# Two-block network on one core: reordering the ends of the SSM and attention stages, a two-step weight split, and two reordered pieces elsewhere

## The chip, the cores and the metric

The kernel runs on one core of one Trainium2 chip. The metric is the device time of one execution in microseconds (us); lower is better. The core has five engines that run their own instruction streams and meet at semaphores: PE (TensorE, matrix products, with its weight loads shown as PEld), DVE (VectorE), ACT (ScalarE), POOL (GpSimd) and SP (SyncE, which issues the DMAs here). Matrix products write into PSUM, which has eight banks; everything else lives in SBUF.

## The reference, cut to what matters

Two blocks run one after the other on 256 tokens of width 1024, in float32. The first block is a Mamba-2 (SSM) layer, a gated FFN, an attention layer and a second FFN; the second block has two layers of retention mixer, cross-attention and FFN. The lines that the change touches compute this:

```python
# end of the SSM layer
y = y.reshape(bsz, seq, SSM_D_INNER) * jax.nn.silu(z.astype(jnp.float32))
yg = y.reshape(bsz, seq, SSM_N_GROUPS, SSM_D_INNER // SSM_N_GROUPS)
yg = yg * lax.rsqrt(jnp.mean(yg * yg, axis=-1, keepdims=True) + GATED_NORM_EPS)
y = yg.reshape(bsz, seq, SSM_D_INNER) * norm_w.astype(jnp.float32)
return y.astype(h.dtype) @ w_out.astype(h.dtype)
...
# end of the attention layer: 8 heads, three dilated groups each, one softmax over all three
o = jnp.einsum('gbsh,gbshd->bshd', wts, jnp.stack(outs, axis=0))
return o.reshape(bsz, seq, ATT_OUT_DIM).astype(h.dtype) @ w_o.astype(h.dtype)
...
# end of a mixer layer
return (g_a * y_a + g_b * y_b) @ w_mix_out
```

## The kernel before, in words

**Products in three parts.** A float32 product is made of three products of rounded halves: `hi*hi`, `hi*lo` and `lo*hi`. Weights arrive by DMA in one of four `raw` buffers, a *unit* of 128 x 2048 at a time. For every unit ACT rounds `raw` into `w_hi` (`split` in ACT's part, L1983), and DVE subtracts to get `w_lo` (`split` in DVE's part, L1149). `w_hi` and `w_lo` have two buffers each, so the split of unit g waits until PE has finished unit g-2. PE then issues 48 products of 128 x 256 for a unit (`body` in `units`, L619 and L620).

**The order is written out by hand.** Each engine's stream is Python code in its own function; semaphores count pieces, and a wait holds up everything behind it on its engine. A *segment* is one weight matrix: `z` (8 units) feeds the gate of the SSM layer, `ssm_out` (8 units of 16 chunks, one output tile each) its output, `att_q` the queries, `att_o` (4 units of 8 chunks, two output tiles each) the output of attention, `mix` the output of a mixer, `glu` the first matrix of a mixer.

**SSM end.** Eight groups of channels each need a root of their own mean square. ACT squares a group (`group_square`, L2114), DVE adds its two halves (`group_halves`, L1433), PE sums over partitions (`group_sums`, L796), ACT takes roots for four groups at once (`group_std`, L2120), DVE inverts (`group_recip`, L1438), PE spreads the eight columns over partitions (`group_roots`, L809), DVE scales the group (`group_scaled`, L1447), ACT rounds it (`group_high`, L2127), POOL makes the rest (L2610), and PE uses the pieces in `groups` (L697 to L700). Batch 0 is groups 0 to 3, batch 1 groups 4 to 7. On PE, batch 0 is spread after unit 6 of `z`; batch 1 after the first eight chunks of `ssm_out` unit 1.

**Attention end.** For a head h: `att_scores` (PE, L901), `att_max` (DVE, L1642 and L1647), `att_exp` (ACT, L2299), `att_recip` (DVE, L1652), `att_norm` (ACT, L2304), `att_turn` (PE transposes, L916), `att_turned` (ACT copies, L2312), `att_out` (PE, L928), `att_high` (ACT, L2317), `att_low` (DVE, L1657). The results of one head are chunk h of the input of `att_o`; `some(u, ks)` issues the products of unit u of `att_o` for the chunks ks only (`some_chunks`, L719 to L721), so they fill the time between steps of the last heads. Heads 6 and 7 run after the last unit of `att_q`. Units 2 and 3 of `att_o` are whole units.

**The third unit of an output segment.** After `ssm_out` and `att_o` comes the residual: DVE adds a unit's bank to `x` and prepares the next norm (`residual`: L1250 and L1254, L1219, L1223). The split of unit 2 has to wait for PE's end of unit 0, and in `att_o` DVE does the residual of unit 0 first.

**Norm sums.** The first three units of a segment after a norm run on the unscaled input; one product of a ones matrix (`norm_stats`, L747) sums the squares. With `wide_tail` it stands in the second tile of unit 0, without it between the two tiles.

## Time and profile before

| what | value |
|---|---|
| median of three runs | 2155.38 us (2155.02 to 2159.3) |
| time of the profiled execution | 2155.32 us |
| span of its trace | 2153.5 us |
| PE busy | 2092.9 us, 97% |
| DVE busy | 1650.6 us, 77% |
| ACT busy | 1064.2 us, 49% |
| POOL busy | 240.1 us, 11% |
| HBM read | 358.37 MB, 167 GB/s over the span |

The profiled execution is one run; its time is 1.82 us more than the span of the trace, which begins at its first and ends at its last instruction. "Busy" counts the time in which an engine had at least one instruction running. A row of a timeline gives start, duration, engine, source line, operation, output and inputs, shape and count; a bracket at its end is the time in which the engine was idle just before, and what ended it. "issue" is written where the profile shows no releaser.

### The profile page before, as it was taken

Reading aid. Unit: us, or ns where it says so; the run is one execution under the profiler, and the core shown is the slowest. Engines: PE = TensorE matmul, PEld = TensorE weight load, DVE = VectorE, ACT = ScalarE, POOL = GpSimd, SP = SyncE. Lnnn points to the kernel's source line nnn. Section 1 sums busy time; section 2 is a strip of 40 time slices with the busy share of each in tenths; the row PEclk is TensorE's granted clock in tenths of the full one; section 3 lists DMA queues with packets and bytes.
Section 4 is the critical chain, followed back from the end, with each engine's and each line's share of the span. In section 5 each row is a group of like instructions: output and inputs, shape, how many; then the busy total and the mean of one; then the engine's idle time right before and its main releaser. Section 6 shows DMA issues by size and latency. Waiting matters only on the chain.

```text
span 2153.5 us, 40098 instructions
## 1 busy us (share of the span) xinstructions
PE 2092.9 (97%) x16388; PEld 2030.6 (94%) x16388; DVE 1650.6 (77%) x2428; ACT 1064.2 (49%) x1274; POOL 240.1 (11%) x168
## 2 busy tenths in 40 slices
PE   8999999999989999999999999999999999999998
PEld 7988999999989999988999989999988999989998
DVE  7877698778769887898976658767698985748765
ACT  6776344346755434346435444434346445345442
POOL 0001035200004520001301000100000300100110
PEclk9999999999999999999999999999999999999999
DMA  6544345354324445443544434445443444434443
GB/s 251 180 165 145 142 177 202 138 208 157 118 110 169 178 162 218 177 168 145 194 166 169 177 130 174 185 148 204 189 172 140 186 176 171 165 134 177 177 159 114
DMA packets 58281, 361.65 MB, mean 168 GB/s; under 512 B 6736, under 2 KB 9360, under 8 KB 21136
## 3 DMA queue, kind: packets, MB, share of 16 engines
q1 hardware_dynamic: 58128, 359.48, 45.5%
q8 instruction: 112, 1.84, 0.3%
q14 instruction: 41, 0.34, 0.0%
HBM read 358.37 MB, written 1.08 MB: 167 GB/s over the span
## 4 chain that ended last, share of the span: by engine, by line
PE 89%; DVE 5%; issue 3%; ACT 2%; POOL 1%; DMA 0%; SPq 0%; DVEq 0%; ACTq 0%; POOLq 0%
PE acc L620 72%; PE acc L619 7%; DVE w_lo L1149 2%; ACT w_hi L1983 1%; PE acc L719 1%; PE acc L721 1%; PE acc L720 1%; PE pA L735 1%; PE pA L974 0%; PE acc L928 0%; PE pB L998 0%; PE pA L742 0%; PE pC L780 0%; PE pB L1060 0%; PE pA L1060 0%
## 5 line engine op out<-in xcount | busy, mean ns | idle before, releaser
L620 PE MATMUL acc<-in_hi,w_hi 128*128 128x256 f32 x4656 | 1309.1, 286 | 36.4 <-issue 20.9
L620 PE MATMUL acc<-in_hi,w_lo 128*128 128x256 f32 x4656 | 1295.9, 284 | 0.0
L620 PE MATMUL acc<-in_lo,w_hi 128*128 128x256 f32 x4656 | 1234.0, 284 | 0.0
L1983 ACT CAST w_hi<-raw 128x2048 fp32r<-128x2048 f32 (+1 forms) x349 | 631.9, 1811 | 720.4 <-PE acc L620 625.3
L1149 DVE TENSOR_TENSOR w_lo<-raw,w_hi 128x2048 fp32r<-128x2048 f32 (+1 forms) x349 | 757.7, 2171 | 275.7 <-ACT w_hi L1983 274.0
L620 PEld LDWEIGHTS acc<-in_hi,w_hi 128*128 128x128 f32 x4656 | 895.7, 193 | 45.7 <-issue 30.7
L620 PEld LDWEIGHTS acc<-in_hi,w_lo 128*128 128x128 f32 x4656 | 895.1, 193 | 0.1
L620 PEld LDWEIGHTS acc<-in_lo,w_hi 128*128 128x128 f32 x4656 | 858.5, 193 | 1.6 <-issue 1.0
L2575 POOL TENSOR_TENSOR in_lo<-arena,in_hi 128x256 f32 (+2 forms) x112 | 145.2, 1297 | 1237.9 <-ACT in_hi L2435 518.9
L1774 DVE SCALAR_TENSOR_TENSOR arena<-arena,cols 128x256 f32<-128x256 f32 x480 | 200.4, 491 | 0.0
L2265 ACT CAST in_hi<-arena 128x256 f32 (+1 forms) x88 | 35.9, 408 | 185.3 <-POOL arena L2585 99.1
L2585 POOL TENSOR_TENSOR arena<-arena 128x256 f32<-128x256 f32 x44 | 82.2, 1868 | 395.3 <-ACT arena L2263 395.3
L1571 DVE SCALAR_TENSOR_TENSOR arena<-acc,cols,arena 128x255 f32<-128x255 f32 (+1 forms) x264 | 115.0, 478 | 8.6 <-DVE arena L1571 0.9
L1568 DVE TENSOR_SCALAR arena<-acc,cols 128x256 f32<-128x256 f32 x132 | 62.2, 500 | 43.0 <-PE acc L620 38.8
L619 PE MATMUL acc<-w_hi,in_hi 128*128 128x512 f32 (+1 forms) x240 | 91.0, 382 | 0.0
L619 PE MATMUL acc<-w_lo,in_hi 128*128 128x512 f32 (+1 forms) x240 | 88.1, 370 | 0.0
L619 PE MATMUL acc<-w_hi,in_lo 128*128 128x512 f32 (+1 forms) x240 | 86.1, 369 | 0.0
L619 PEld LDWEIGHTS acc<-w_hi,in_hi 128*128 128x128 f32 x240 | 45.3, 189 | 7.8 <-issue 0.5
L619 PEld LDWEIGHTS acc<-w_lo,in_hi 128*128 128x128 f32 x240 | 45.3, 189 | 7.7
L619 PEld LDWEIGHTS acc<-w_hi,in_lo 128*128 128x128 f32 x240 | 44.3, 189 | 8.0 <-issue 1.0
L719 PE MATMUL acc<-in_hi,w_hi 128*128 128x256 f32 x160 | 46.0, 287 | 3.1 <-issue 3.1
L2034 ACT CAST in_hi<-arena 128x512 fp32r<-128x512 f32 (+1 forms) x48 | 31.4, 658 | 34.8 <-DVE arena L1308 34.4
(274 smaller groups left out, 1587.7 us busy)
## 6 DMA issues: line engine op xcount, KB each, us to landing
raw<-in_wide SPq DMA_DIRECT2D x285, 1024.0 KB, 4.8
raw<-in_narrow SPq DMA_DIRECT2D x64, 704.0 KB, 3.9
arena<-cs_rows SPq DMA_DIRECT2D x16, 256.0 KB, 5.8
arena<-in_mem SPq DMA_DIRECT2D x3, 1024.0 KB, 6.9
x<-in_x SPq DMA_DIRECT2D x4, 256.0 KB, 6.3
raw<-in_wide SPq DMA_DIRECT2D x2, 512.0 KB, 6.0
tables<-in_tables SPq DMA_DIRECT2D x1, 1024.0 KB, 15.3
arena<-cs_rows SPq DMA_DIRECT2D x16, 64.0 KB, 6.0
```

The costliest lines, as they stand in the source:

```text
L619: return mm(outs[m], moving[:, c, at], w[:, k, :], start=start, stop=stop)
L620: return mm(outs[m], w[:, k, at], moving[:, c, :], start=start, stop=stop)
L719: mm(out, hi[:, k, at], in_hi[:, c, :], start=k == 0 and m == 0, stop=False)
L1149: tt(w_lo[g % 2][:, 0:n], raw[g % RAW][:, 0:n], w_hi[g % 2][:, 0:n], ALU.subtract).then_inc(lo_ready, 1)
L1568: E.mark(ts(out, bank, w(2), None, ALU.mult) if bias is None else ts(out, bank, w(2), bias, ALU.mult, ALU.add))
L1571: ins = stt(out=o, in0=bank[:, 0:T - n], scalar=w(2 - n), in1=o, op0=ALU.mult, op1=ALU.add)
L1774: ins = stt(out=cvo[:, c, :], in0=src, scalar=w, in1=cvo[:, c, :], op0=ALU.mult, op1=ALU.add)
L1983: copy(w_hi[g % 2][:, 0:n], raw[g % RAW][:, 0:n]).then_inc(hi_ready, 1)
L2034: copy(in_hi[:, slots(chunk0 + n * each, each), :], src[:, n * each:(n + 1) * each, :]).then_inc(inh_ready, 1)
L2265: copy(in_hi[:, bass.ds(u + DC, 1), :], f_h[:, r, :].unsqueeze(1)).then_inc(inh_ready, 1)
L2575: tt(in_lo[:, d, :], src(u, j), in_hi[:, d, :], ALU.subtract).then_inc(gin_ready, 1)
L2585: tt(f_h[:, j % 2, :], f_s[:, j % 2, :], f_v[:, j % 2, :], ALU.mult).then_inc(hid_ready, 1)
```

## The change

Six edits, none of which changes the computation or the number of matrix products:

1. `group_roots(0)` moves into unit 6 of `z`, behind 39 of its 48 products (`within`). DVE's `group_scaled(0)` and ACT's four `group_high` move up with it.
2. `group_roots(1)` stands right behind the last `group_sums`, ahead of the eight chunks of `ssm_out` unit 1. On ACT the table load for the root stands ahead of the square of group 7, and the weight split of `ssm_out` unit 1 stands behind that square; on DVE that split stands behind `group_recip(1)`.
3. Unit 2 of `ssm_out` and unit 2 of `att_o` are split in two halves on ACT and on DVE; PE starts such a unit at the first half and waits for the second in its middle.
4. Heads 6 and 7 of attention: scores, pieces of `att_o`, transposes and outputs are interleaved in another order on PE, and `att_high`, `att_low`, exponentials and scalings on ACT and DVE.
5. In `mix` the piece (unit 0, chunks 4 and 5) goes ahead of the piece (unit 1, chunks 0 and 1). This runs twice, once in each layer.
6. `glu` of layer 1 has its norm sum between the two tiles of unit 0.

```diff
+    stepped = {s.base + 2: n + 2 for n, s in enumerate(s for s in segs if s.name in ("ssm_out", "att_o"))}
+    def halves_of_unit(g, buf):
+        if g == segs[2].base + 2:
+            return buf[:, 0:WIDE // 2], buf[:, WIDE // 2:]
+        both = buf[:].rearrange("p (k m n) -> p k m n", k=DC, m=2)
+        return both[:, :, 0, :], both[:, :, 1, :]
...
 # PE, body of a unit
-                    if g:
+                    if g in stepped:
+                        pe.wait_ge(half_hi, stepped[g])
+                        pe.wait_ge(half_lo, stepped[g])
+                    elif g:
...
+                                if g in stepped and m * nk + k == tiles * nk // 2:
+                                    pe.wait_ge(hi_ready, g + 1)
+                                    pe.wait_ge(lo_ready, g + 1)
...
+                                if within and m == 1 and k == nk // 2:
+                                    within(j)
...
 # PE, SSM end
+                def within_second(j):
                     if j == 6:
                         group_roots(0)
-                project("z", after=second_half)
+                project("z", after=second_half, within=within_second)
...
                     group_sums(g)
+                group_roots(1)
                 groups(1, early_groups)
-                group_roots(1)
...
 # PE, attention end
+                some(0, (0, 1))
                 att_scores(6)
-                some(0, (0, 1, 2, 3))
                 att_out(5, False)
+                some(0, (2, 3))
+                att_scores(7)
+                some(0, (4,))
                 att_turn(6)
-                att_scores(7)
+                some(0, (5,))
+                some(1, (0, 1))
                 att_out(6, False)
-                some(0, (4, 5))
-                some(1, (0, 1))
+                some(1, (2,))
                 att_turn(7)
+                some(1, (3,))
                 some(0, (6,))
-                some(1, (2,))
                 att_out(7, False)
-                some(1, (3, 4))
+                some(1, (4, 5))
                 some(0, (7,))
-                some(1, (5, 6, 7))
+                some(1, (6, 7))
...
 # PE, glu and mix
-                            early=3 + 3 * l, stats=norm_stats if l else two_norm_stats, wide_tail=True)
+                            early=3 + 3 * l, stats=norm_stats if l else two_norm_stats, wide_tail=l == 0)
...
                     some(0, (0, 1, 2, 3))
+                    some(0, (4, 5))
                     some(1, (0, 1))
-                    some(0, (4, 5))
                     some(0, (6, 7))
...
 # DVE and ACT, split of a stepped unit
+                    dve.wait_ge(half_hi, stepped[g])
+                    tt(a[0], b[0], c[0], ALU.subtract).then_inc(half_lo, 1)
+                    dve.wait_ge(hi_ready, g + 1)
+                    tt(a[1], b[1], c[1], ALU.subtract).then_inc(lo_ready, 1)
...
+                    copy(a[0], b[0]).then_inc(half_hi, 1)
+                    copy(a[1], b[1]).then_inc(hi_ready, 1)
```

The first place is ACT at the SSM end, from the square of the last groups on. The names are: `w_hi<-raw` a weight split, `act_scratch` the small instruction that brings in the root's table, `small<-pB` the roots of a batch, `in_hi<-arena` the rounded groups, `arena<-arena` a square, `acc<-acc` the silu of a unit of `z`. Before:

```order
L2109 COPY arena<-pD 128x256
L2220 ACT_TABLE_LOAD
L2220 ACTIVATE acc<-acc 128x512
L2114 ACTIVATE arena<-arena 128x2x256 x2
L2127 CAST in_hi<-arena 128x512 x4
L2220 ACTIVATE acc<-acc 128x512
L2114 ACTIVATE arena<-arena 128x2x256
L1983 CAST w_hi<-raw 128x2048
L2114 ACTIVATE arena<-arena 128x2x256
L2023 ACT_TABLE_LOAD
L2023 ACTIVATE act_scratch<-cols 128x1
L2120 ACTIVATE small<-pB,cols 128x8
```

And with the change:

```order
L2143 COPY arena<-pD 128x256
L2162 CAST in_hi<-arena 128x512 x4
L2255 ACT_TABLE_LOAD
L2255 ACTIVATE acc<-acc 128x512
L2148 ACTIVATE arena<-arena 128x2x256 x3
L2255 ACTIVATE acc<-acc 128x512
L2057 ACT_TABLE_LOAD
L2057 ACTIVATE act_scratch<-cols 128x1
L2148 ACTIVATE arena<-arena 128x2x256
L2017 CAST w_hi<-raw 128x2048
L2155 ACTIVATE small<-pB,cols 128x8
```

The four rounded groups now come ahead of the silu of unit 6, the table for the roots ahead of the last square, and a weight split stands between the last square and the roots of batch 1.

The second place is DVE in the same stretch, from the halves of groups 4 and 5 (`arena<-arena 128x256 x2`) to the first steps of the residual. `arena<-pD` is the carried part of group 7, `arena<-arena,acc` its gate, `arena<-arena,cols,pA` and `pB` the scaling of batch 1. Before:

```order
L1433 TENSOR_TENSOR arena<-arena 128x256 x2
L1417 TENSOR_TENSOR arena<-pD,arena 128x256
L1420 TENSOR_TENSOR arena<-arena 128x2x128
L1427 TENSOR_TENSOR arena<-arena,acc 128x512
L1433 TENSOR_TENSOR arena<-arena 128x256
L1149 TENSOR_TENSOR w_lo<-raw,w_hi 128x2048
L1433 TENSOR_TENSOR arena<-arena 128x256
L1438 RECIPROCAL small<-small 128x8
L1447 SCALAR_TENSOR_TENSOR arena<-arena,cols,pA 128x256 x4
L1447 SCALAR_TENSOR_TENSOR arena<-arena,cols,pB 128x256 x4
L1209 MEMSET arena 128x256
L1149 TENSOR_TENSOR w_lo<-raw,w_hi 128x2048
```

And with the change:

```order
L1461 TENSOR_TENSOR arena<-arena 128x256 x2
L1445 TENSOR_TENSOR arena<-pD,arena 128x256
L1448 TENSOR_TENSOR arena<-arena 128x2x128
L1455 TENSOR_TENSOR arena<-arena,acc 128x512
L1461 TENSOR_TENSOR arena<-arena 128x256 x2
L1466 RECIPROCAL small<-small 128x8
L1177 TENSOR_TENSOR w_lo<-raw,w_hi 128x2048
L1475 SCALAR_TENSOR_TENSOR arena<-arena,cols,pA 128x256 x4
L1475 SCALAR_TENSOR_TENSOR arena<-arena,cols,pB 128x256 x4
L1237 MEMSET arena 128x256
L1172 TENSOR_TENSOR w_lo<-raw,w_hi 128x1024
L1174 TENSOR_TENSOR w_lo<-raw,w_hi 128x1024
```

The split of `ssm_out` unit 1 has moved from between the last two halves to behind the reciprocal, and the split of unit 2 is now two instructions of half the width.

The third place is ACT at the attention end, from the exponential of head 6 (128x384 and 128x768 are its two token tiles) to the transposed copies of head 7. Each `in_hi<-acc` is an `att_high`. Before:

```order
L2299 ACTIVATE arena,small<-arena,small 128x384
L2299 ACTIVATE arena,small<-arena,small 128x768
L2304 ACTIVATE arena<-arena,small 128x384
L2304 ACTIVATE arena<-arena,small 128x768
L2317 CAST in_hi<-acc 128x256
L2312 COPY arena<-acc 128x256
L2312 COPY arena<-pD 128x512
L2312 COPY arena<-acc 128x384
```

And with the change:

```order
L2335 ACTIVATE arena,small<-arena,small 128x384
L2353 CAST in_hi<-acc 128x256
L2335 ACTIVATE arena,small<-arena,small 128x768
L2340 ACTIVATE arena<-arena,small 128x384
L2340 ACTIVATE arena<-arena,small 128x768
L2348 COPY arena<-acc 128x256
L2348 COPY arena<-pD 128x512
L2348 COPY arena<-acc 128x384
```

The `att_high` of head 5 has moved from behind the scalings of head 6 to between its two exponentials; that of head 6 stands between the two scalings of head 7 in the same way.

## Rows read from the trace of the kernel before

**Rows 1.** Waits of PE, whole span: us in total, times, longest us.
```profile
PE acc L719 <- issue: 3.1, 2, 1.6
...
PE acc L916 <- DVE in_lo L1657: 2.2, 2, 1.7
```

**Rows 2.** The chain that ended last: start, duration, one unit of 48 products.
```profile
560.32 5.75 PE acc L620 x48
```

**Rows 3.** Timeline of PE at the SSM end: start, duration, and idle before.
```profile
195.77 0.59 PE L776 MATMUL pD<-arena 128*128 128x256 f32 x2
...
197.32 1.16 PE L809 MATMUL pA<-ident,small 128*128 128x128 f32 x8
...
199.12 0.36 PE L620 MATMUL acc<-in_hi,w_hi 128*128 128x256 f32 x1
...
229.89 0.36 PE L620 MATMUL acc<-in_hi,w_hi 128*128 128x256 f32 x1 [1.57 <-issue]
```

**Rows 4.** Timeline of DVE at the SSM end.
```profile
204.45 2.38 DVE L1433 TENSOR_TENSOR arena<-arena 128x256 f32<-128x256 f32 x2
...
208.37 0.69 DVE L1427 TENSOR_TENSOR arena<-arena,acc 128x512 f32<-128x512 f32 x1
...
213.21 0.20 DVE L1438 RECIPROCAL small<-small 128x8 f32<-128x8 f32 x1 [1.00 <-ACT small L2120]
218.27 1.66 DVE L1447 SCALAR_TENSOR_TENSOR arena<-arena,cols,pA 128x256 f32<-128x256 f32 x4 [4.86 <-PE pA L809]
```

**Rows 5.** Timeline of ACT at the SSM end.
```profile
201.04 2.17 ACT L2127 CAST in_hi<-arena 128x512 fp32r<-128x512 f32 x4
...
206.16 1.90 ACT L1983 CAST w_hi<-raw 128x2048 fp32r<-128x2048 f32 x1
...
209.74 1.28 ACT L2023 ACT_TABLE_LOAD   x1
211.04 0.20 ACT L2023 ACTIVATE act_scratch<-cols 128x1 f32<-128x1 f32 x1
212.91 0.27 ACT L2120 ACTIVATE small<-pB,cols 128x8 f32<-128x8 f32 x1 [1.67 <-PE pB L796]
```

**Rows 6.** Timeline of POOL at the SSM end.
```profile
201.73 7.66 POOL L2610 TENSOR_TENSOR in_lo<-arena,in_hi 128x512 fp32r<-128x512 f32 x4 [201.28 <-ACT in_hi L2127]
219.88 5.01 POOL L2610 TENSOR_TENSOR in_lo<-arena,in_hi 128x512 fp32r<-128x512 f32 x4 [10.48 <-ACT in_hi L2127]
```

**Rows 7.** Windows: length, PE, PEld, DVE, ACT, POOL busy, PEclk, DMA.
```profile
212.00:220.00 8.00, 7.01 (x45) 6.82 (x46) 2.14 (x7) 0.93 (x3) 0.12 (x1) 0.79 0.38 131
```

**Rows 8.** Timeline of PE at the attention end.
```profile
598.06 0.94 PE L901 MATMUL pA<-arena 128*128 128x128 f32 x6 [1.45 <-DVE arena L1667]
...
626.80 0.36 PE L620 MATMUL acc<-in_hi,w_hi 128*128 128x256 f32 x1 [2.45 <-ACT w_hi L1983]
```

**Rows 9.** Timeline of DVE at the attention end.
```profile
600.13 0.42 DVE L1657 TENSOR_TENSOR in_lo<-acc,in_hi 128x256 fp32r<-128x256 f32 x1
...
622.23 0.76 DVE L1254 TENSOR_TENSOR x<-acc,x 128x256 f32<-128x256 f32 x2 [0.98 <-PE acc L721]
...
624.41 2.29 DVE L1149 TENSOR_TENSOR w_lo<-raw,w_hi 128x2048 fp32r<-128x2048 f32 x1
```

**Rows 10.** Two lines by themselves: duration ns min/median/max, first and last start.
```profile
L2135 ACT CAST w_hi<-raw x1: 1047/1047/1047, 7.0 to 7.0; 128x1024 fp32r<-128x1024 f32 x1
...
L1461 DVE TENSOR_TENSOR w_lo<-raw,w_hi x2: 1218/1219/1220, 9.3 to 13.1; 128x1024 fp32r<-128x1024 f32 x2
```

**Rows 11.** Timeline of POOL at `mix` of layer 0.
```profile
1181.85 2.88 POOL L2575 TENSOR_TENSOR in_lo<-arena,in_hi 128x512 fp32r<-128x512 f32 x1 [2.88 <-ACT in_hi L2491]
```

**Rows 12.** Timelines of DVE and of PE at `glu` of layer 1.
```profile
1490.94 0.42 DVE L1239 TENSOR_TENSOR arena<-arena 128x256 f32<-128x256 f32 x1
...
1494.29 0.59 PE L747 MATMUL pA<-arena,ones 128*128 128x256 f32 x2
...
1507.67 0.36 PE L620 MATMUL acc<-in_hi,w_hi 128*128 128x256 f32 x1 [0.33 <-issue]
```

More of the change, by code:

```diff
@@ L574, in parts, with units @@
                 return [(range(each * p, each * (p + 1)), high + per * (p + 1), low, made_low + per * (p + 1)) for p in range(n)]
-            def units(name, second_half=None, after=None, needs=None, bank=None, early=None, early_at=0, stats=None, wide_tail=False):
+            def units(name, second_half=None, after=None, needs=None, bank=None, within=None, early=None, early_at=0, stats=None, wide_tail=False):
                 seg = take(name)
@@ L1147, in split @@
                 n = sizes[g]
+                if g in stepped:
+                    a, b, c = (halves_of_unit(g, v) for v in (w_lo[g % 2], raw[g % RAW], w_hi[g % 2]))
+                    dve.wait_ge(half_hi, stepped[g])
+                    tt(a[0], b[0], c[0], ALU.subtract).then_inc(half_lo, 1)
+                    dve.wait_ge(hi_ready, g + 1)
+                    tt(a[1], b[1], c[1], ALU.subtract).then_inc(lo_ready, 1)
+                    return
                 dve.wait_ge(hi_ready, u + (seg.base + 1))
@@ L1531, in mamba @@
                         ssd_inner(n - 1)
-                        if g == 6:
-                            group_scaled(0)
                         if n < GROUPS_S:
@@ L1553, in mamba @@
                             group_recip(0)
+                            group_scaled(0)
                 group_halves(6)
-                split(GROUPS_S + 1, z, GROUPS_S + 1)
                 group_halves(7)
                 group_recip(1)
+                split(GROUPS_S + 1, z, GROUPS_S + 1)
                 group_scaled(1)
@@ L1701, in attention @@
                         att_low(outs_at[j])
-                for h in (6, 7):
-                    att_max(h, 0)
-                    att_max(h, 1)
-                    att_recip(h, 0)
-                    att_recip(h, 1)
-                    if h == 6:
-                        att_low(5)
+                att_max(6, 0)
+                att_max(6, 1)
+                att_recip(6, 0)
+                att_low(5)
+                att_recip(6, 1)
+                att_max(7, 0)
+                att_max(7, 1)
+                att_recip(7, 0)
+                att_recip(7, 1)
                 att_low(6)
@@ L1982, in split @@
                     act.wait_ge(unit_done, u + (seg.base - 1))
+                if g in stepped:
+                    a, b = (halves_of_unit(g, v) for v in (w_hi[g % 2], raw[g % RAW]))
+                    copy(a[0], b[0]).then_inc(half_hi, 1)
+                    copy(a[1], b[1]).then_inc(hi_ready, 1)
+                    return
                 copy(w_hi[g % 2][:, 0:n], raw[g % RAW][:, 0:n]).then_inc(hi_ready, 1)
@@ L2116, in group_std @@
             def group_std(batch):
-                root_table()
+                if batch == 0:
+                    root_table()
                 act.wait_ge(group_mm, batch + 1)
@@ L2230, in mamba @@
                         if g == 6:
+                            for i in range(4):
+                                group_high(i)
                             gate_silu(6)
@@ L2235, in mamba @@
                         if g == 6:
-                            for i in range(4):
-                                group_high(i)
+                            group_square(6)
                     else:
@@ L2247, in mamba @@
                             group_std(0)
-                group_square(6)
+                root_table()
+                group_square(7)
                 split(GROUPS_S + 1, z, GROUPS_S + 1)
-                group_square(7)
                 group_std(1)
@@ L2363, in attention @@
                         att_high(outs_at[j])
-                for h in (6, 7):
-                    att_exp(h, 0)
-                    att_exp(h, 1)
-                    att_norm(h, 0)
-                    att_norm(h, 1)
-                    att_high(h - 1)
-                    for part in range(3):
-                        att_turned(h, part)
+                att_exp(6, 0)
+                att_high(5)
+                att_exp(6, 1)
+                att_norm(6, 0)
+                att_norm(6, 1)
+                for part in range(3):
+                    att_turned(6, part)
+                att_exp(7, 0)
+                att_exp(7, 1)
+                att_norm(7, 0)
+                att_high(6)
+                att_norm(7, 1)
+                for part in range(3):
+                    att_turned(7, part)
                 att_high(7)
```

## The prediction

> **What bounds the kernel now.** I read the page's first part, then the waits of PE, then timelines of each engine in the stretches that the diff touches, and the clock of those stretches. PE is busy for 97% of the span (the table above), so the kernel is a string of matrix products, and an edit that leaves their number alone can only win PE's idle time: 2153.5 - 2092.9 = 60.6 us in all. A unit of 48 products takes 5.75 us, 0.12 each [rows 2]. In the stretches that the change touches PE's waits are: at the SSM end 1.57 us before `ssm_out` unit 2 [rows 3] and the rest of a thin stretch from 208 to 225 in which sums, roots and pieces wait for one another; at the attention end 1.45 us before the scores of head 6 and 2.45 us before `att_o` unit 2 [rows 8], and 2.2 us before two transposes [rows 1]; in `mix` 3.1 us in two waits, one for each layer [rows 1]; in `glu` of layer 1 0.33 us before unit 3 [rows 12]. Where "issue" is named, the wait ends with a `w_lo` of DVE.
>
> The profiled execution took 2155.32 us, 1.82 more than its span; the sum is made against it. It lies 0.06 below the median of the three runs, so the prediction is for either.
>
> **Roots of batch 0 (no gain by itself, a start for the rest).** On PE the eight products move, none is added: `z` unit 7 begins when it did, 199.12 [rows 3]. They now start at 197.32, after 9 more products of the unit (1.1 us) and the state and diagonal products (195.77 to 197.32, 1.55) [rows 3], so with the change at 194.7. DVE can scale once the first half of the roots is out, 1.16 later [rows 3], and takes twice 1.66 [rows 4]: 195.9 to 199.2. And ACT's weight split for `ssm_out` unit 0 waits for the end of unit 6, which is 1.8 later than now, so it ends near 199.9. ACT then rounds the four groups in 2.17 us [rows 5], 200.0 to 202.2; after that come a table load of 1.28 [rows 5] and the silu of unit 6, until about 204.1. DVE gates group 6 in 0.69 [rows 4] and starts on the halves of groups 4 and 5 at 204.9, against 204.45 now.
>
> **Batch 1 (gain 5.0, with the next edit).** POOL's four lows start with the first rounded group at 200.7, and take 7.7 us beside a busy DVE, 5.0 otherwise [rows 6]. So they still run when DVE does those halves, and I take DVE's present speed beside them: from the start of the halves to the end of gate 7 now 204.45 to 209.06, 4.6 us, of which the two halves are 2.38 [rows 4]. That gives 209.5. What now follows is shorter. The table for the roots is loaded before, while ACT would wait. Square of group 7: 210.2. The moved weight split, 1.9 long [rows 5], is the piece that stands ahead of the roots on ACT: 212.1. The sums on PE are done by then (halves of 7 end near 210.6, sums 0.6 later). From the roots' start to the reciprocal's end 0.5, 212.91 to 213.41 now [rows 4, 5]: 212.6. Then DVE's `w_lo`, 2.2: 214.8, and the scaling starts there instead of at 218.27 [rows 4], **3.5 us earlier**. PE waits from the sums' end at about 211 to 212.6, spreads the roots (1.8), waits for `w_lo`, and runs the early chunks of unit 1 (24 products, 2.9) beside the scaling. POOL's second four lows follow the scaling at the present distance (218.27 to 219.88, then 5.01 [rows 4, 6]), end at 221.4, and set the end of units 0 and 1 as they do now. So everything behind them comes 3.5 earlier.
>
> **`ssm_out` unit 2 in two halves.** A half costs ACT 1.05 and DVE 1.22 [rows 10]. Unit 0 ends 24 products (2.9) before unit 1, so 2.3 of half split are hidden, and the 1.57 [rows 3] goes. The second half is there 1.2 later and is wanted 2.9 later. Unit 3 keeps a margin of about 0.9. SSM end: 3.5 + 1.57 = **5.0**. Bounds: if the lows did not slow DVE (0.75 less 2.38 is 1.6 of the 4.6), 6.8; if another two collide in the same way and the clock falls behind the thin stretch, as it does now between 212 and 220 (a mean of 0.79 over 8 us, that is 3.4 us at 1.2 GHz instead of 2.4 [rows 7], which cost up to 1.7), then 2.0.
>
> A rule against it: the profile has 1.28 for a table load, and the next instruction follows 0.02 us behind it [rows 5], so I take 1.28. "ScalarE: Activation LUTs" in the Trainium skill, section "What ACT_TABLE_LOAD costs", counts another 1.38 us of drain with each switch; with it the load ahead of the silu of unit 6 would hold the chain by 1.4 more, and the time would be 2146.1.
>
> **Attention end (gain 2.4).** PE comes out of the last `att_out` of the loop at 596.5. Pieces (0; 0, 1) fill the 1.45 up to 598.06. `att_out(5)` then needs the low of head 4, which ends at 600.55 [rows 9]; it waits 0.4. Pieces and the scores of head 7 stand ahead of the transposes of head 6, whose 1.74 goes: exponentials, scalings and the low of head 5 are done by 606.1, and PE arrives at 606.9. The transposes of head 7 wait for the second scaling of head 7, which on ACT now stands behind the high of head 6, and that behind `att_out(6)`: I have 612.3 + 0.4 + 0.9 = 613.6, PE there at 613.0, a wait of 0.6 against 0.5 now. So to the end of unit 0 3.7 of waits become 1.1, and 6 products more stand ahead (0.7): 1.9 earlier. Then DVE's residual of unit 0, 2.2 us (622.23 to 624.41 [rows 9]), the half split 1.22, and PE starts unit 2 with a wait of about 2.1, since only 12 products cover it instead of 18. The second half delays DVE's `w_lo` of unit 3 by nothing, but unit 3 now waits 0.3 for it, since PE starts 1.1 earlier relative to DVE. Sum 2.4. Bounds: no row shows a split with a stride (eight pieces of 128 columns here); the nearest rows are the plain half (1.05, 1.22 [rows 10]) and the plain whole (1.90 [rows 5]; 2.29 [rows 9]). I take the half. At the whole's price both halves last 2.3, unit 3 comes 2.3 later and the gain is 0.1; with no wait left over, 3.1.
>
> **`mix`, twice (gain 2.9).** Piece (0; 4, 5) needs the third low of POOL, over at 1184.73 [rows 11], and stands in a wait of 1.55 that ends with DVE's split [rows 1]: its 12 products (1.44) run free, in each layer. The last low is there before PE arrives at the chunks 6 and 7. Unit 0 ends 1.4 earlier, and its residual with it. Bounds 2.5 to 3.1.
>
> **`glu` of layer 1 (gain 0.3).** The ones product goes 16 products, 1.9 us, ahead of 1494.29; the sum that it reads is over at 1491.37 [rows 12], so it waits for nothing. Root, reciprocal and the splits of units 2 and 3 follow by over 1 us, and the 0.33 before unit 3 goes. Bounds 0 and 0.33; a loss is ruled out by the 1 us of margin.
>
> **Sum:** 5.0 + 2.4 + 2.9 + 0.3 = 10.6; 2155.3 - 10.6 = **2144.7 us**, 0.5% less. About 0.2% (4.3 us) is what a measurement here can tell from no change.
>
> **Rivals.**
> - *The root chain takes the gain back.* Behind the sums PE now has nothing until roots, reciprocal and `w_lo` are through. If that chain is 3.5 later than I have it, only the two-step unit is won: 2148.2. For it: every step waits for the one before on three engines. Against: today's chain has 4.86 of idle DVE ahead of its scaling [rows 4].
> - *The strided halves cost as much as wholes*: attention gives 0.1, 2147.0.
> - *The waits only move*: neither end wins, as the next event is late by as much; `mix` and `glu` remain, 2152.1.
> - *Slower: the clock.* PE's thin stretch begins a little earlier and has a longer single wait (211 to 212.6, then for `w_lo`). If the clock falls there and stays at 1.2 GHz through `ssm_out`, each us costs half a us; it outweighs 10.6 once it stays low for 21.2 us, and over the six whole units (34.5 us) it would give 2144.7 + 34.5 = 2179.2. Against it: now the low stretch ends after 3.4 us while PE runs on without a break [rows 7]. "TensorE: Matmul & The Clock Gate" in the Trainium skill, Part 1, has throttled as the default and activity as what releases it, which by that rule would end the stretch as the trace shows.
>
> **Chances.** Forecast, with its bounds, 0.70; root chain 0.12; strided halves 0.08; waits only move 0.06; clock 0.03; other 0.01. Range: the best ends together (6.8 + 3.1 + 3.1 + 0.3) give 2142.0; upward the chain and the strided halves alone are 2148.2 and 2147.0, and part of both 2149.5. So 2142.0 to 2149.5. Faster by over 0.2%: the first three cases, 0.90; within: 0.06 and part of the rest, 0.07; slower 0.03.
>
> **What would show it.** PE's roots of batch 0 near 194.7 within unit 6; the scaling of batch 1 near 214.8; no wait before `ssm_out` unit 2; in attention no wait of over 0.7 but one of about 2 before `att_o` unit 2; in `mix` a wait of 0.1 to 0.2 in place of 1.55. Wrong it is if `att_o`'s half splits last near 2 us, if the scaling starts after 217, or if a low clock lasts longer than 3.4 us there.

## The result, and the profile after

The changed kernel took **2141.36 us** (median of five runs, 2139.32 to 2144.02) against 2155.38 for the kernel before, a ratio of 0.9931 with a 95% interval of 0.9917 to 0.9946. Predicted were 2144.7 and 2142.0 to 2149.5: the direction is right, the first median lies 0.64 us below the range. Two more comparisons, made later with the experiments, gave 2143.86 against 2153.33 (0.9954, 0.9941 to 0.9968) and 2144.44 against 2156.05 (0.9947, 0.9934 to 0.9960). All 17 runs of the changed kernel have a mean of 2142.3, all 39 of the kernel before 2155.6: 13.3 us less.

The profiled execution took 2141.69 us, its span is 2139.8. First PE at the SSM end, in the timeline (start, duration, engine, line, operation, tiles, count, and in brackets the idle time before and what ended it); [rows 3] are the same places before:

```profile
193.87 1.05 PE L825 MATMUL pA<-ident,small 128*128 128x128 f32 x8
...
198.28 0.39 PE L631 MATMUL acc<-in_hi,w_hi 128*128 128x256 f32 x1
...
209.02 0.61 PE L812 MATMUL pB<-ones,arena 128*128 128x1 f32 x4 [0.18 <-DVE arena L1461]
210.75 1.16 PE L825 MATMUL pA<-ident,small 128*128 128x128 f32 x8 [1.13 <-DVE small L1466]
...
222.69 0.28 PE L631 MATMUL acc<-in_hi,w_hi 128*128 128x256 f32 x1
```

The roots of batch 0 stand within `z` unit 6, unit 7 starts at 198.28 (called **z7** from here; 199.12 before), the roots of batch 1 at 210.75, and `ssm_out` unit 2 follows without a wait at 222.69 (229.89 before). From z7 to unit 2 it is 24.41 us instead of 30.77. PE has the same products ahead of z7 in both kernels, in another order; the first experiment takes up the 0.84 by which z7 itself comes earlier. DVE, ACT and POOL in the same stretch ([rows 4 to 6] before):

```profile
194.96 1.65 DVE L1475 SCALAR_TENSOR_TENSOR arena<-arena,cols,pA 128x256 f32<-128x256 f32 x4 [1.35 <-PE pA L825]
...
203.77 1.85 DVE L1461 TENSOR_TENSOR arena<-arena 128x256 f32<-128x256 f32 x2
...
207.16 0.69 DVE L1455 TENSOR_TENSOR arena<-arena,acc 128x512 f32<-128x512 f32 x1
...
210.50 0.20 DVE L1466 RECIPROCAL small<-small 128x8 f32<-128x8 f32 x1 [1.53 <-ACT small L2155]
210.62 2.24 DVE L1177 TENSOR_TENSOR w_lo<-raw,w_hi 128x2048 fp32r<-128x2048 f32 x1
212.77 1.65 DVE L1475 SCALAR_TENSOR_TENSOR arena<-arena,cols,pA 128x256 f32<-128x256 f32 x4
```

```profile
199.05 2.19 ACT L2162 CAST in_hi<-arena 128x512 fp32r<-128x512 f32 x4
201.26 1.28 ACT L2255 ACT_TABLE_LOAD   x1
202.55 0.58 ACT L2255 ACTIVATE acc<-acc 128x512 f32<-128x512 f32 x1
...
207.88 0.63 ACT L2148 ACTIVATE arena<-arena 128x512 f32<-128x512 f32 x1 [1.17 <-DVE arena L1455]
208.42 1.88 ACT L2017 CAST w_hi<-raw 128x2048 fp32r<-128x2048 f32 x1
210.20 0.26 ACT L2155 ACTIVATE small<-pB,cols 128x8 f32<-128x8 f32 x1
```

```profile
199.76 7.01 POOL L2652 TENSOR_TENSOR in_lo<-arena,in_hi 128x512 fp32r<-128x512 f32 x4 [199.31 <-ACT in_hi L2162]
214.37 5.05 POOL L2652 TENSOR_TENSOR in_lo<-arena,in_hi 128x512 fp32r<-128x512 f32 x4 [7.60 <-ACT in_hi L2162]
```

The scaling of batch 1 starts at 212.77, z7 + 14.49; before it was z7 + 19.15. In place of the 4.86 of idle DVE ahead of it [rows 4] stands its `w_lo`, 2.24 long. The halves of groups 4 and 5 last 1.85 instead of 2.38.

Next PE, then DVE at the attention end ([rows 8, 9] before):

```profile
606.08 0.44 PE L934 MATMUL acc<-ident,arena 128*128 128x128 f32 x2 [0.59 <-ACT arena L2340]
...
616.42 0.36 PE L631 MATMUL acc<-in_hi,w_hi 128*128 128x256 f32 x1 [2.11 <-issue]
622.73 0.36 PE L631 MATMUL acc<-in_hi,w_hi 128*128 128x256 f32 x1 [0.32 <-issue]
```

```profile
612.91 0.76 DVE L1282 TENSOR_TENSOR x<-acc,x 128x256 f32<-128x256 f32 x2 [0.99 <-PE acc L737]
...
615.10 1.22 DVE L1172 TENSOR_TENSOR w_lo<-raw,w_hi 128x1024 fp32r<-128x1024 f32 x1
616.23 1.22 DVE L1174 TENSOR_TENSOR w_lo<-raw,w_hi 128x1024 fp32r<-128x1024 f32 x1
...
628.74 0.76 DVE L1282 TENSOR_TENSOR x<-acc,x 128x256 f32<-128x256 f32 x2 [0.15 <-PE acc L631]
```

The long waits of the last heads are gone, but 2.11 before `att_o` unit 2 is left. DVE works from 612.91 on with 0.15 of idle up to its last split of the stage. From the ones product of the norm ahead of attention to the one behind it, it is 176.4 us instead of 178.8 (the changed kernel, then the kernel before):

```profile
457.69 0.59 PE L763 MATMUL pA<-arena,ones 128*128 128x256 f32 x2
...
634.06 0.70 PE L763 MATMUL pA<-arena,ones 128*128 128x256 f32 x2 [0.41 <-DVE arena L1303]
```

```profile
465.06 0.59 PE L747 MATMUL pA<-arena,ones 128*128 128x256 f32 x2
...
643.91 0.70 PE L747 MATMUL pA<-arena,ones 128*128 128x256 f32 x2 [0.41 <-DVE arena L1275]
```

The wait of 1.55 in each `mix` is gone: between 1160 and 1200 the waits of PE list one of 0.3, where before there was the 1.6 of L719 [rows 1] beside it. Between the ones products around the first `mix` it is 87.7 us (1116.57 to 1204.28) instead of 89.2 (1126.52 to 1215.70). In `glu` of layer 1, PE's timeline shows the ones product after the first tile, and no wait from there to the end of unit 3 ([rows 12] before):

```profile
1480.90 0.59 PE L763 MATMUL pA<-arena,ones 128*128 128x256 f32 x2
```

### The profile page after: what moved, and what is told of

It reads as the page before. It is cut to its first block, busy times and chain, and to the rows that moved or that the text cites. A ratio compares the mean times of both kernels' runs of the same rounds, so it can differ in the third digit from the quotient of the medians.

```text
span 2139.8 us, 40107 instructions
## 1 busy us (share of the span) xinstructions
PE 2089.4 (98%) x16388; PEld 2028.2 (95%) x16388; DVE 1649.2 (77%) x2430; ACT 1062.3 (50%) x1276; POOL 239.7 (11%) x168
## 4 chain that ended last, share of the span: by engine, by line
PE 90%; DVE 4%; issue 3%; ACT 2%; POOL 1%; DMA 0%; SPq 0%; DVEq 0%; ACTq 0%; POOLq 0%
PE acc L631 73%; PE acc L630 7%; DVE w_lo L1177 1%; ACT w_hi L2017 1%; PE acc L735 1%; PE acc L736 1%; PE acc L737 1%; PE acc L946 1%; PE pA L751 1%; PE pA L995 0%; PE pB L1019 0%; PE pA L758 0%; PE pD L1106 0%; PE pB L1081 0%; PE pA L1081 0%
## 5 line engine op out<-in xcount | busy, mean ns | idle before, releaser
L1803 DVE SCALAR_TENSOR_TENSOR arena<-arena,cols 128x256 f32<-128x256 f32 x480 | 200.1, 487 | 0.0
```

Of the source, the lines that this page charges most:

```text
L1803: ins = stt(out=cvo[:, c, :], in0=src, scalar=w, in1=cvo[:, c, :], op0=ALU.mult, op1=ALU.add)
```

## The experiments

Three landmarks serve throughout: z7; `ssm_out` unit 2, counted from z7; and the distance between the ones products of the norms ahead of and behind attention ("norm to norm"). At the same length of low clock, differences of under 1 us can be read from them, while the times of one kernel differ by 8 (2139.1 to 2147.2 after). Every figure of a stage comes from one profile of its kernel.

### What in the first 200 us is chance, and how long the clock is low

Edit: none; the two kernels again, on three occasions.

> The kernel before, once more, for its trace. In the profiles so far the stretches of low clock lie in other places in each kernel: before at 148.1 and 213.0 (3.4 us each), after at 164.5 and none near 213, the four variants 3.4 or 6.8 us near 212 and near 620. Theory K, their places are chance: here some of them lie elsewhere than in the first profile, z unit 7 starts anywhere from 198.2 to 200.2, and if none falls on the early pieces of unit 1 the scaling of batch 1 comes 1.1 earlier than z7 + 19.15. Rival L, the program fixes them: a low stretch within 1 us of 148.1 and of 213.0, z unit 7 within 0.1 of 199.12, scaling at z7 + 19.15.

> The changed kernel, once more. Theory K (low clock falls by chance): z unit 7 elsewhere than 198.28 by 0.2 us or more; ssm_out unit 2 at z7 + 24.4 if no low stretch lies between 208 and 225, up to z7 + 26.1 if one of 3.4 us does; from the ones product at 465 of before (the norm ahead of attention) to the next one 176.4 without and some 177.4 with a low stretch near 620; times spread over 2139 to 2144. Rival L (the program fixes them): no low stretch near 212 or 620, z unit 7 at 198.28, and the gain of 14 us is the change's own.

> The changed kernel a third time, for its median and its stages. The sum over stages, each compared at the same low clock, is 5.7 to 6.2 (SSM end), 2.4 to 2.7 (attention), 3.0 (mix), 0.7 (glu): 11.8 to 12.6 together. Theory A, that sum is the change's gain and the rest of the first 14.0 and of the second 9.5 is the scatter of the first 200 us and of the low stretches: median 2141 to 2144, gain 10 to 14 against the kernel before of this call. Rival B, the change also wins some 2 us outside of these stages: gain over 13 again, with z unit 7 at 198.3 or earlier and SSM end at z7 + 24.4.

> The kernel before, a third profile. Its SSM end has been 30.77 from z unit 7 to ssm_out unit 2 with 3.4 us of low clock and 31.46 with 6.8; with none, PE's early pieces of unit 1 take 2.9 instead of 4.0 and the roots follow 1.1 earlier, so 29.7; norm to norm around attention 178.8 with none and 180.1 with 3.4 us of low clock. z unit 7 anywhere from 194 to 200.

> The kernel before. Theory A, the change shortens the low clock of the SSM end, since PE waits less there: here 6.8 us of it in most profiles, ssm_out unit 2 at z7 + 31.4 to 32.1. Rival B, chance: 0 or 3.4 us as often as 6.8, unit 2 at z7 + 29.7 to 30.8.

> The changed kernel. Theory A: 0 or 3.4 us of low clock in the SSM end, unit 2 at z7 + 24.4 to 24.6. Rival B: 6.8 as often as not, unit 2 at z7 + 25.8.

> The kernel before, as in the run of the same name with a 4: by theory A 6.8 us of low clock in the SSM end and unit 2 at z7 + 31.4 to 32.1, by rival B as often 0 or 3.4 us and z7 + 29.7 to 30.8.

> The changed kernel, as in the run of the same name with a 4: by theory A 0 or 3.4 us of low clock in the SSM end and unit 2 at z7 + 24.4 to 24.6, by rival B 6.8 us as often and z7 + 25.8.

Each trace lists the granted clock of every stretch; it is 1 or 0.5, the two levels of 2.4 and 1.2 GHz. Measured (us; the first row of each kernel is the profile that is shown above and ahead of the prediction; times are of the profiled execution):

| kernel | time | z7 | low clock at the SSM end | z7 to unit 2 | low clock at the attention end | norm to norm |
|---|---|---|---|---|---|---|
| before | 2155.3 | 199.12 | 3.4 | 30.77 | 0 | 178.8 |
| before, again | 2153.1 | 195.22 | 6.8 | 31.46 | 3.4 | 180.1 |
| before, third | 2160.8 | 202.04 | 6.8 | 32.05 | 3.4 | 180.3 |
| before, 4 | 2153.9 | 195.16 | 6.8 | 32.07 | 3.4 | 180.3 |
| before, 5 | 2155.0 | 197.07 | 6.8 | 31.49 | 3.4 | 180.1 |
| changed | 2141.7 | 198.28 | 0 | 24.41 | 0 | 176.4 |
| changed, again | 2139.1 | 194.19 | 3.4 | 24.61 | 3.4 | 177.4 |
| changed, third | 2139.6 | 194.93 | 3.4 | 24.53 | 3.4 | 177.4 |
| changed, 4 | 2140.2 | 196.64 | 0 | 24.43 | 0 | 176.4 |
| changed, 5 | 2140.1 | 194.98 | 6.8 | 25.77 | 0 | 176.4 |

The start of z7 scatters by 8 us over the ten: theory K, and the 0.84 was chance. The means are 197.7 before and 195.8 after, but the eight variants below, whose work ahead of z7 is that of one of the two kernels, start it between 196.2 and 200.1, at 198.3 in the mean. The third profile of before, at 202.04, lies outside of the 194 to 200 expected for it. The third comparison of the changed kernel fits its theory A: its median, 2144.44, lies 0.4 above the 2141 to 2144 expected, its gain of 11.6 within 10 to 14.

The low stretches at the SSM end are not the program's alone either: 0, 3.4 or 6.8 in one kernel. They are shorter with the change, a mean of 6.1 us before and 2.7 after; but the fifth profile of the changed kernel, with 6.8, went against its theory A, and two variants below with the same SSM end have 3.4 and 6.8. That the change shortens them is likely from these profiles, and why it would is not shown.

The change also alters what a low stretch costs. Two windows of 16 us from z7 + 8 on, of the fourth profile of before and the fifth of the changed kernel, with the clock as the third value from the right, both with 6.8 us at half clock:

```profile
203.00:219.00 16.00, 13.11 (x79) 12.02 (x78) 8.68 (x16) 5.47 (x9) 4.20 (x4) 0.79 0.25 95
```

```profile
203.00:219.00 16.00, 14.70 (x101) 14.53 (x101) 8.16 (x15) 6.32 (x10) 5.50 (x5) 0.79 0.19 67
```

In the first window, of before, PE shows 79 products, in the second 101. PE in the same profile of before, while the clock is low:

```profile
209.17 0.56 PE L697 MATMUL acc<-in_hi,w_hi 128*128 128x256 f32 x1
...
212.73 1.91 PE L700 MATMUL acc<-in_lo,w_hi 128*128 128x256 f32 x8
214.43 1.15 PE L809 MATMUL pA<-ident,small 128*128 128x128 f32 x8
```

The 24 early products of unit 1 take 5.26 us (209.17 to 214.43) instead of 2.9, and the roots stand behind them. In the changed kernel the roots come first, at z7 + 12.48 or 12.49 in all five profiles. There 3.4 us of low clock cost 0.1 to 0.2 (24.53 and 24.61 against 24.41 and 24.43). But 6.8 us cost 1.35 (25.77), for in that profile the half clock meets the roots themselves, which last 3.44 (207.46 to 210.90) instead of 2.21 (210.75 to 212.96):

```profile
207.46 2.08 PE L825 MATMUL pA<-ident,small 128*128 128x128 f32 x8 [1.12 <-DVE small L1466]
...
210.90 0.56 PE L713 MATMUL acc<-in_hi,w_hi 128*128 128x256 f32 x1
```

Before, 6.8 us cost 0.7 to 1.3 more than 3.4 did; no profile of it has none.

### The step alone: both orders of the SSM end undone

```diff
-                    within(j == 6): group_roots(0)
+                    after unit 6: group_roots(0)
-                group_roots(1); groups(1, early_groups)
+                groups(1, early_groups); group_roots(1)
...
```

(and the same on DVE and ACT, as before the change)

> The SSM end's reordering (roots of batch 0 in mid-unit, and the order of batch 1) is undone; the two-step units, attention, mix and glu stay as changed. Landmark: from the start of z unit 7 to the start of ssm_out unit 2, 30.77 us before (199.12 to 229.89) and 24.41 us after (198.28 to 222.69), 6.36 won. Theory A, the two parts add up, 4.8 from the shorter chain and 1.57 from the step: 29.2 us here, no wait before unit 2, total 2141.4 + 4.8 = 2146.2. Rival B, the step alone wins nothing, since the second half of the split only moves the wait into the unit: 30.8 us, with 1.5 of idle at unit 2's middle or before unit 3, total 2147.8. On the 0.84 us by which z unit 7 already came earlier after the change: chance, if this run's start of z unit 7 lies anywhere from 198.2 to 199.2; caused, if it lies within 0.1 of 198.28 in every kernel that has the two-step units.

2150.03, ratio to before 0.9967 (0.9954 to 0.9979). z7 to unit 2 is 30.15, no wait before unit 2, with 6.8 us of low clock: against 31.46 to 32.07 at the same length of it, the step alone wins 1.3 to 1.9. Theory A, once it is counted at equal clock. The total came out 3.8 above A's: 0.9 of it because that sum started from 2141.4, a lucky median, where the mean of the changed kernel is 2142.3, and some 1.0 from the low clock (30.15 for 29.2). The rest is not explained; the six runs lie between 2145.72 and 2151.17.

### Each order alone, and no steps

```diff
-                            group_recip(0); group_scaled(0)
+                            group_recip(0)        # e2: group_scaled(0) at unit 6, roots behind unit 6, highs behind squares
...
-                group_halves(7); group_recip(1); split(...)
+                split(...); group_halves(7); group_recip(1)   # e3, with groups(1) ahead of group_roots(1)
...
-    stepped = {...}
+    stepped = {}                                              # e4
```

> Only the first part is undone: the roots of batch 0 stand behind z unit 6 again, DVE scales batch 0 at the head of z unit 6's step, ACT rounds its groups behind the squares. The order of batch 1 stays as changed. Landmark: start of z unit 7 to the start of batch 1's scaling, 19.15 us before, 14.49 after. Theory A, the order of batch 1 wins most and the early roots only a little: table at about z7 + 7, square of group 7 at z7 + 10, split, roots, w_lo, so scaling at z7 + 15.1 (0.6 later than after), total 2142. Rival B, the early roots are what moves POOL's lows out of the way of the halves and are needed for the gain: halves of groups 4 and 5 at 2.3 us or more instead of 1.85 and scaling at z7 + 16.5 or later, total 2143.4 or more.

> Only the second part is undone: PE has the early pieces of unit 1 ahead of the roots of batch 1 again, DVE its w_lo ahead of the halves of group 7, ACT its weight split ahead of the square of group 7 and the table load behind it. The early roots of batch 0 stay. Theory A: the early roots alone win about 0.7, scaling at z7 + 18.4 (19.15 before, 14.49 after), ssm_out unit 2 at z7 + 28.3, total 2141.4 + 3.9 = 2145.3. Rival B, the early roots carry the gain: scaling at z7 + 16.5 or earlier, total 2143.5 or less.

> Both two-step units are whole again; all orders stay as changed. ssm_out: theory A, a wait of 1.4 to 1.6 before unit 2 and unit 2 at z7 + 25.9 (24.41 after). Rival B, unit 2 later by less than 0.5. att_o: theory D, DVE has worked without a gap from the residual of unit 0 on, and sets the end of the stage: its two halves cost 2.44 and a whole 2.28, so unit 2 starts some 1.1 later, but the ones product of the next norm comes no later (0.2 earlier to 0.2 later). Rival E, the step's 1.1 is handed on to the norm: 1.0 later. Total by A and D 2142.9, by A and E 2144.0, by B and D 2141.5.

| kernel | time, ratio to before | scaling of batch 1 | z7 to unit 2 | low clock there |
|---|---|---|---|---|
| early roots undone | 2144.00, 0.9937 (0.9921 to 0.9954) | z7 + 15.11 | 25.22 | 3.4 |
| order of batch 1 undone | 2146.90, 0.9950 (0.9934 to 0.9967) | z7 + 18.51 | 28.38 | 3.4 |
| steps undone | 2146.31, 0.9945 (0.9929 to 0.9962) | z7 + 14.60 | 27.39 | 6.8 |

Against the changed kernel at the same length of low clock (24.57 at 3.4, 25.77 at 6.8) the early roots are worth 0.65, the order of batch 1 3.8, the step 1.6: together 6.1, and each within 0.2 of theory A's share (0.6, 3.9, 1.5); the total with no steps came out 3.4 above its 2142.9, its four runs anywhere from 2142.95 to 2149.79. Without the early roots, DVE's timeline shows the collision again, but only part of it arrives at the scaling:

```profile
204.66 2.36 DVE L1459 TENSOR_TENSOR arena<-arena 128x256 f32<-128x256 f32 x2
...
214.44 1.65 DVE L1473 SCALAR_TENSOR_TENSOR arena<-arena,cols,pA 128x256 f32<-128x256 f32 x4
```

So B of the early roots is half right: the halves are back at 2.36, the scaling only 0.6 later. With no steps the waits before unit 2 of `ssm_out` and of `att_o` are these:

```profile
227.51 0.36 PE L631 MATMUL acc<-in_hi,w_hi 128*128 128x256 f32 x1 [1.57 <-issue]
...
622.45 0.55 PE L631 MATMUL acc<-in_hi,w_hi 128*128 128x256 f32 x1 [3.17 <-ACT w_hi L2017]
```

In `att_o` norm to norm is 179.4 with 6.8 us of low clock, which no other profile has there, so D and E are not told apart by this run.

### The collision of POOL and DVE

```diff
-                    tt(in_lo[:, d, :], xbc[:, 2 * g:2 * g + 2, :], ...)
+                    w = 8 if g < 4 else T
+                    tt(in_lo[:, d, 0:w], xbc[:, 2 * g:2 * g + 2, 0:w], ...)
```

> The changed kernel, with POOL's four lows of batch 0 cut to 8 of their 256 columns (the rest of these low parts is left out), so that POOL is idle beside DVE's halves of groups 4 and 5. It prices the collision of POOL and DVE that the prediction put into the chain. Theory A, it is on the chain: the halves of 4 and 5 take 0.8 instead of 1.85, gate of group 7 ends near z7 + 8.6 instead of z7 + 9.57, scaling of batch 1 starts at z7 + 13.6 instead of z7 + 14.49. Rival B, ACT's table load and weight split set the chain: halves at 0.8 as well, but scaling less than 0.3 earlier.

DVE's, POOL's and ACT's timeline (z7 is 196.21 here):

```profile
201.71 0.88 DVE L1461 TENSOR_TENSOR arena<-arena 128x256 f32<-128x256 f32 x2
...
203.70 0.69 DVE L1455 TENSOR_TENSOR arena<-arena,acc 128x512 f32<-128x512 f32 x1
...
209.84 1.65 DVE L1475 SCALAR_TENSOR_TENSOR arena<-arena,cols,pA 128x256 f32<-128x256 f32 x4
```

```profile
197.69 2.33 POOL L2653 TENSOR_TENSOR in_lo<-arena,in_hi 128x16 fp32r<-128x16 f32 x4 [197.24 <-ACT in_hi L2162]
```

```profile
207.26 0.27 ACT L2155 ACTIVATE small<-pB,cols 128x8 f32<-128x8 f32 x1 [0.29 <-PE pB L812]
```

The halves fall to 0.88, the scaling starts at z7 + 13.63 instead of 14.49 and unit 2 at 23.54: theory A. 0.87 us is what the collision still costs the changed kernel. B has a part in it: gate 7 ends 1.39 earlier (z7 + 8.18 instead of 9.57), of which 0.5 is lost again, as ACT is still at its table and the roots then wait for PE's sums.

How the two engines collide is seen in the single halves, first of the kernel before, then of the changed one with the POOL instruction beside its second half:

```profile
204.45 0.93 DVE L1433 TENSOR_TENSOR arena<-arena 128x256 f32<-128x256 f32 x1
205.30 1.52 DVE L1433 TENSOR_TENSOR arena<-arena 128x256 f32<-128x256 f32 x1
```

```profile
203.77 0.42 DVE L1461 TENSOR_TENSOR arena<-arena 128x256 f32<-128x256 f32 x1
204.22 1.40 DVE L1461 TENSOR_TENSOR arena<-arena 128x256 f32<-128x256 f32 x1
203.83 1.51 POOL L2652 TENSOR_TENSOR in_lo<-arena,in_hi 128x512 fp32r<-128x512 f32 x1
```

Alone a half takes 0.42. Before, both halves are held up; in the changed kernel the first is free, and the second ends 0.28 after POOL's instruction does (205.62 and 205.34). By "SBUF: two separate sides" of "SBUF — State Buffer" in the Trainium skill, a DVE instruction with two inputs in SBUF and a POOL instruction that reads SBUF need the same pair of ports; whichever is first has it for its whole length, and the other one waits; the second half, which ends only after POOL's instruction, agrees.

### The order of the heads undone

```diff
-                some(0, (0, 1)); att_scores(6); att_out(5, False); some(0, (2, 3)); att_scores(7)
+                att_scores(6); some(0, (0, 1, 2, 3)); att_out(5, False); att_turn(6); att_scores(7)
...
```

> Only the order of the last two heads of attention is undone (on PE, DVE and ACT); att_o unit 2 stays in two steps. Landmark: from the ones product of the norm ahead of attention to that of the norm behind it, 178.86 before, 176.4 after (2.5 won), 177.4 in three variants with 3.4 us of low clock near 620. Theory A, the order wins all of it, the step nothing: 178.8 with no low stretch near 620, 179.8 with one of 3.4 us. Rival B, the step wins 1.0 of it: 177.8 and 178.8. Total by A 2141.4 + 2.4 = 2143.8, by B 2142.8.

2144.29, ratio 0.9957 (0.9942 to 0.9972). Norm to norm 178.3 with no low stretch, between A and B: of the 2.4 the order wins 1.9, the step 0.5. PE's waits are the old ones, but unit 2 starts after 1.39 instead of 2.45:

```profile
599.55 0.41 PE L934 MATMUL acc<-ident,arena 128*128 128x128 f32 x2 [1.75 <-DVE in_lo L1681]
...
618.38 0.36 PE L631 MATMUL acc<-in_hi,w_hi 128*128 128x256 f32 x1 [1.39 <-issue]
```

### The ones product of `glu` put back

```diff
-                            ..., wide_tail=l == 0)
+                            ..., wide_tail=True)
```

> Only the place of the ones product in glu of layer 1 is put back (behind 24 more products of unit 0). The sum predicted 0.3 for it; the profiles show 0.7 less from mix of layer 1 on (13.72 instead of 13.05 by the end). Landmark: from the ones product at the end of ffn layer 0 (1301.0 before, 1289.6 after) to that of the second layer (1870.8, 1857.1): 569.8 before, 567.5 after. Theory A, glu gives 0.7: 568.2 here. Rival B, it gives 0.3 and mix of layer 1 1.9: 567.8.

568.1 us, 0.1 from theory A's figure: of the 2.2 that the change wins here `glu` gives 0.6, and the other 1.6 are won without it. The stretch of `mix` of layer 1, from the ones product ahead of it to the one behind, is 111.5 here and with the change, 112.9 before. No run puts `mix` back; its share is read from the two stretches in which no other edit lies, 1.5 in each.

### A version with two small additions

```diff
-                for g in range(GROUPS_S):        # POOL
+                for g in range(GROUPS_S - 2):    # 6 and 7 of batch 1: DVE, behind group_scaled(1)
...
-                att_high(6); att_norm(7, 1)      # ACT
+                att_norm(7, 1); att_high(6)
```

> The changed kernel with two small additions where its profile still shows PE waiting. (a) The lows of groups 6 and 7 in batch 1 go from POOL to DVE, which is idle there for 4.9 us; POOL keeps 4 and 5. (b) On ACT the second scaling of head 7 goes ahead of the high of head 6, which waits 1.5 us for PE. Theory A, the waits of 0.73 (late lows) and 0.59 (transposes of head 7) go and nothing takes their place: ssm_out unit 2 at z7 + 23.7 (24.41 and 24.61 after), norm to norm around attention 175.8 without a low stretch near 620 and 176.8 with one (176.4 and 177.4 after), total 1.3 less than the changed kernel of the same call. Rival B, (a) only moves the wait, since DVE's two lows run beside POOL's and slow it: POOL's two lows at 3.5 us instead of 2.5, unit 2 within 0.2 of z7 + 24.4. Rival C, (b) wins nothing since head 6 comes later by as much: 176.4 and 177.4.

2143.45, ratio to before 0.9940 (0.9926 to 0.9954), beside 0.9947 for the changed kernel measured with it: not told apart. Norm to norm is 176.1 with no low clock, 0.3 less than 176.4, for a new wait stands in place of half of the old one; the stretch of the first `mix` takes 0.4 more (88.1 against 87.7), all of it in one wait before a unit (0.67 at 1187.63, against 0.29), for a reason that is not known. PE at the attention end:

```profile
606.12 0.41 PE L934 MATMUL acc<-ident,arena 128*128 128x128 f32 x2 [0.30 <-DVE in_lo L1689]
```

At the SSM end the wait for the late lows is gone, but unit 2 comes at z7 + 24.55 with 3.4 us of low clock, as it does without the edit (24.53, 24.61). What (a) gives at full clock stays open.

## Why the prediction was right or wrong

**The failed step is the SSM end's sum of 5.0**, and in it the speed at which DVE was taken to run beside POOL, and the one profile that the sum was made against. The means of the five profiles of each kernel are 31.57 and 24.75 from z7 to unit 2: 6.8. Two things make the difference of 1.8, 0.95 (25.70 expected for the 24.75) and 0.80 (30.77 taken for the 31.57):

- *The chain of batch 1 was put 1.2 too late.* The forecast had the scaling at 214.8, which is z7 + 15.68; it is z7 + 14.49. The early roots came as said (194.7 is z7 - 4.42; measured z7 - 4.41), and the halves started at z7 + 5.49 for 5.78. Then "I take DVE's present speed beside them" failed: from the halves' start to the end of gate 7 it was 4.08 (203.77 to 207.85) instead of 4.6, since of the two halves only the second was held up by POOL. The forecast's own figures had POOL start 4.2 ahead of the halves (200.7 and 204.9) where it is 2.7 in [rows 4, 6], so that the same speed could not be taken over. With the early roots undone the halves are back at 2.36 and the scaling is 0.6 later. By the end of gate 7 the forecast is 0.8 late. The rest are hand-offs: square, split, root and reciprocal took 2.85 from there (to 210.70), where 3.1 was assumed. A table load costs 1.28, starts 0.02 behind the rounding ahead of it, and the silu follows within 0.01, so the sum with 1.38 of drain per switch ("What ACT_TABLE_LOAD costs" in "ScalarE: Activation LUTs" of the Trainium skill), 2146.1, is ruled out by the rows.
- *The profile of before that the sum was made against was its best of five in this stretch*: 30.77, the others 31.46 to 32.07. It has 3.4 us of low clock, the others 6.8. The sum had the clock as a risk of the change alone. But the kernel before pays for it too, by products ahead of the roots at half clock; the changed one pays nearly nothing for 3.4 us (24.41 to 24.61 with 0 or 3.4) and 1.35 for 6.8.

At equal low clock the SSM end gives 6.2 (3.4 us) and 5.7 to 6.3 (6.8 us). The step's share, 1.57, was right (1.6, and 1.3 to 1.9 by itself).

**Attention, 2.4, was right**: 2.4 with no low clock, 2.7 to 3.0 with 3.4 us. By parts it was right too: of the order 1.9 were expected and 1.9 measured, and the waits left over are 0.41, 0.59, 2.11 and 0.32 for the 0.4, 0.6, 2.1 and 0.3 expected. Strided halves cost what plain ones do, 1.22 on DVE; that rival falls. The 2.11 before unit 2 looks like more to win, but DVE is busy almost without a gap from there to the norm; no run removes this wait, and where the step shortened it by 1.06 (2.45 to 1.39) it won 0.5.

**`mix`, 2.9, was right**: 1.5 in each. **`glu`, 0.3, was too small**, and its bound of 0.33 with it: 0.6. A wait that a row gives as 0.33 costs more: the last product before it starts at 1507.07, the next at 1507.67, 0.48 more than the pace of 0.12. A later wait has also become shorter, 0.51 (at 1566.06) before and 0.36 now; but it is 0.35 with the ones product put back as well, so it is not this edit's, and its cause stays open.

**The sum** by the five profiles of each is 6.8 + 3.1 + 1.5 + 2.1 (`glu` and second `mix`) = 13.5, with what the clock gives counted in; the means of all runs differ by 13.3. At equal low clock it is about 12.2. The gains of the three comparisons, 14.0, 9.5 and 11.6, lie on either side of it: scatter, of which that of z7 is seen in the profiles. Chance has its part in the miss, too: over all 17 runs the changed kernel's mean, 2142.3, lies within the range, near its lower end, and the second and third medians lie within 1 us of the 2144.7. The gain is understated all the same.

The rivals: nothing was taken back by the root chain, and the waits did not move. The clock fell at the SSM end in three of the five changed profiles, in one of them for longer than the 3.4 us that were named as a sign of being wrong; but it fell there in all five of before, four times for 6.8, and it never stayed low through `ssm_out`. What the range lacked is the scatter of a median of a few runs, some 2 us, beside the bounds of the terms.

What decides whether the clock falls in a given execution stays open. "TensorE: Matmul & The Clock Gate" (Part 1) of the Trainium skill has activity as what releases the clock; that each low stretch at the two ends was over while PE ran on without a break agrees.

## What to carry to other kernels

Before you price a change of a few us, look at several profiles of the kernel before, stage by stage, from a landmark just ahead of the edit: the whole time has 8 us of scatter, while at the same length of low clock a stage repeated within 0.1 in the changed kernel and within 0.6 in the one before. In a chain over several engines put the few instructions on which the others wait ahead of the many products that only fill: here the order of batch 1 won 3.8 us, and 3.4 us of slow clock then cost next to nothing. When two engines can hold each other up, do not carry a measured speed over to another order; see which instructions will meet. And where the engine behind a wait has no gap until the stage's end, shortening that wait wins less than the row says (0.5 for 1.06 here).

## What was not expected of the hardware

- The same instructions met 0, 3.4 or 6.8 us of half clock at the same place in different executions, and a wait of 2.1 to 2.5 before `att_o` unit 2 came with a low stretch in some and without in others.
- A wait of x in the rows of PE costs some 0.16 more from product to product: for the 2.11 at 616.42 the products start 2.39 apart (the last one at 614.03), 2.27 more than the pace.
